# Stick-breaking attention: heads skewed by one more step, a third work tile, a smaller mask product, two modulation products moved

### Which function is being tuned?

```python
def stick_breaking_attention(h, w_qkv, w_o):
    qkv = (h @ w_qkv).reshape(B, S, 3, SB_HEADS, SB_HEAD_DIM)
    ...
    for blk in range(S // Q_BLOCK):              # two blocks of 128 queries
        t0 = blk * Q_BLOCK
        L = t0 + Q_BLOCK
        z = jnp.einsum('bhqd,bhkd->bhqk', q[:, :, t0:L], k[:, :, :L])
        mask = s_idx[None, :] < t_idx[:, None]
        log_keep = jnp.where(mask, jax.nn.log_sigmoid(-z), 0.0)
        later = lax.cumsum(log_keep, axis=3, reverse=True) - log_keep
        w = jnp.where(mask, jnp.exp(jax.nn.log_sigmoid(z) + later), 0.0)
        outs.append(jnp.einsum('bhqk,bhkd->bhqd', w, v[:, :, :L]))
    ...
    return o @ w_o
```

### What was edited?

The work tiles become three. On TensorE the sums of a head are now issued two heads behind its scores and the value product four heads behind; ScalarE's second Exp follows two heads behind and its copy of the result four. VectorE does the three operations of the current head first and adds the previous head's sums after them. The 0/1 mask product covers the first and the last 128 of the 384 columns; the middle ones, where the mask is 1, are left. The last two modulation products of the value slabs leave their place ahead of the stage and follow VectorE's fourth turn (`h == 3`). ScalarE's table load moves ahead of its last copy of the values. The output product waits for two heads at each of its first eight chunks instead of for all sixteen at its start.

```diff
-        sb_z = view(6144, 2, 3, 384)
+        sb_z = view(6144, 3, 3, 384)
@@ ScalarE, the value slabs
+                        if last and p == 1 and s.arg["heads"] == SB_H:
+                            act.preload_act_table_set("natural_log_exp_and_others")
@@ ScalarE, the stage
-                act.preload_act_table_set("natural_log_exp_and_others")
-                for h in range(SB_H + 2):
+                for h in range(SB_H + 4):
...
-                        wait_up(act, st_sp, 3 * (h - 1))
-                        if h >= 2:
-                            act.wait_ge(st_r, h - 1)
+                        wait_up(act, st_r, h - 2)
...
-                    if 1 <= h <= SB_H:
-                        k = h - 1
+                    if 2 <= h < SB_H + 2:
+                        k = h - 2
                         act.wait_ge(st_v, k + 1)
...
-                    if h >= 2:
-                        k = h - 2
+                    if h >= 4:
+                        k = h - 4
@@ VectorE, the value slabs
-                        mods(s, b, p, is_first, last)
+                        if not (s.arg["heads"] == SB_H and last and p == 1):
+                            mods(s, b, p, is_first, last)
@@ VectorE, the stage
+                for h in range(SB_H + 4):
+                    if h < SB_H:
+                        z, w, zm = pb[0][:, h % 2, 0:384], sb_z[:, h % 3, 0, :], sb_z[:, h % 3, 1, :]
+                        dve.wait_ge(st_ln, h + 1)
+                        wait_up(dve, st_w, h - 2)
+                        nc.vector.tensor_tensor(zm, z, masks[:, 384:768], ALU.add).then_inc(st_sp, 1)
+                        nc.vector.scalar_tensor_tensor(out=w, in0=z, scalar=0.0, in1=w, op0=ALU.max, op1=ALU.add)\
+                            .then_inc(st_sp, 1)
+                        dve.wait_ge(st_sp, 3 * h + 2)
+                        nc.vector.tensor_tensor(edges(w), edges(w), edges(masks[:, 0:384]), ALU.mult).then_inc(st_sp, 1)
                     if 1 <= h <= SB_H:
                         k = h - 1
                         dve.wait_ge(st_r, k + 1)
-                        nc.vector.tensor_tensor(sb_z[:, k % 2, 1, :], pb[1][:, k % 2, 0:384], sb_z[:, k % 2, 1, :],
+                        nc.vector.tensor_tensor(sb_z[:, k % 3, 1, :], pb[1][:, k % 2, 0:384], sb_z[:, k % 3, 1, :],
                                                 ALU.add).then_inc(st_v, 1)
...
-                    if h >= 2:
-                        k = h - 2
+                    if h >= 4:
+                        k = h - 4
...
+                    if h == 3:
+                        mods(sv, sv.bodies - 1, 1, False, True)
@@ TensorE, the output product
-                        pe.wait_ge(st_lo, SB_H)
...
+                                pe.wait_ge(st_lo, 2 * k + 2)
@@ TensorE, the stage
-                        wait_up(pe, st_sp, 3 * (h - 1))
+                        wait_up(pe, st_sp, 3 * h - 4)
...
-                    if 1 <= h <= SB_H:
-                        k = h - 1
+                    if 2 <= h < SB_H + 2:
+                        k = h - 2
                         pe.wait_ge(st_sp, 3 * (k + 1))
...
-                    if h >= 2:
-                        k = h - 2
+                    if h >= 4:
+                        k = h - 4
                         pe.wait_ge(st_w, k + 1)
```

More of the change, by code:

```diff
@@ L330, in build @@
         l_i, l_t = e_plain[:, 0, RC:2 * RC, :], e_plain[:, 1, RC:2 * RC, :]
-        assert free0 + 4096 <= 11392 and 8320 + 2 * RC * P <= 11392 and 6144 + 2304 <= 11392
+        assert free0 + 4096 <= 11392 and 8320 + 2 * RC * P <= 11392 and 6144 + 3456 <= 11392
         mod_first = [e_plain[:, e, DC * k:DC * (k + 1), :].rearrange("p a b -> p (a b)")
@@ L979, in do_stick @@
             def do_stick(n):
-                act.preload_act_table_set("natural_log_exp_and_others")
-                for h in range(SB_H + 2):
+                for h in range(SB_H + 4):
                     if h < SB_H:
                         act.wait_ge(st_z, h + 1)
-                        z, w = pb[0][:, h % 2, 0:384], sb_z[:, h % 2, 0, :]
-                        wait_up(act, st_sp, 3 * (h - 1))
-                        if h >= 2:
-                            act.wait_ge(st_r, h - 1)
+                        z, w = pb[0][:, h % 2, 0:384], sb_z[:, h % 3, 0, :]
+                        wait_up(act, st_r, h - 2)
                         link(nc.scalar.activation(w, z, ACT.Abs))
@@ L991, in do_stick @@
                         nc.scalar.activation(w, w, ACT.Ln, bias=1.0).then_inc(st_ln, 1)
-                    if 1 <= h <= SB_H:
-                        k = h - 1
+                    if 2 <= h < SB_H + 2:
+                        k = h - 2
                         act.wait_ge(st_v, k + 1)
-                        nc.scalar.activation(sb_z[:, k % 2, 2, :], sb_z[:, k % 2, 1, :], ACT.Exp).then_inc(st_w, 1)
-                    if h >= 2:
-                        k = h - 2
+                        nc.scalar.activation(sb_z[:, k % 3, 2, :], sb_z[:, k % 3, 1, :], ACT.Exp).then_inc(st_w, 1)
+                    if h >= 4:
+                        k = h - 4
                         r = HD * (k % 2)
@@ L1684, in do_stick @@
             def do_stick(n):
+                edges = lambda v: v.rearrange("p (b c) -> p b c", b=3)[:, 0:3:2, :]
+                sv = next(s for what, s in plan if what == "slabs" and s.kind == "v" and s.arg["heads"] == SB_H)
                 dve.wait_ge(masks_in, 16)
-                for h in range(SB_H + 2):
-                    if 1 <= h <= SB_H:
-                        k = h - 1
-                        dve.wait_ge(st_r, k + 1)
-                        nc.vector.tensor_tensor(sb_z[:, k % 2, 1, :], pb[1][:, k % 2, 0:384], sb_z[:, k % 2, 1, :],
-                                                ALU.add).then_inc(st_v, 1)
+                for h in range(SB_H + 4):
                     if h < SB_H:
-                        z, w, zm = pb[0][:, h % 2, 0:384], sb_z[:, h % 2, 0, :], sb_z[:, h % 2, 1, :]
+                        z, w, zm = pb[0][:, h % 2, 0:384], sb_z[:, h % 3, 0, :], sb_z[:, h % 3, 1, :]
                         dve.wait_ge(st_ln, h + 1)
-                        wait_up(dve, st_w, h - 1)
+                        wait_up(dve, st_w, h - 2)
                         nc.vector.tensor_tensor(zm, z, masks[:, 384:768], ALU.add).then_inc(st_sp, 1)
@@ L1701, in do_stick @@
                         dve.wait_ge(st_sp, 3 * h + 2)
-                        nc.vector.tensor_tensor(w, w, masks[:, 0:384], ALU.mult).then_inc(st_sp, 1)
-                    if h >= 2:
-                        k = h - 2
+                        nc.vector.tensor_tensor(edges(w), edges(w), edges(masks[:, 0:384]), ALU.mult).then_inc(st_sp, 1)
+                    if 1 <= h <= SB_H:
+                        k = h - 1
+                        dve.wait_ge(st_r, k + 1)
+                        nc.vector.tensor_tensor(sb_z[:, k % 3, 1, :], pb[1][:, k % 2, 0:384], sb_z[:, k % 3, 1, :],
+                                                ALU.add).then_inc(st_v, 1)
+                    if h >= 4:
+                        k = h - 4
                         r = HD * (k % 2)
@@ L1877, in operands_ready @@
             def operands_ready(s, b, p, is_first):
-                if s.kind == "out" and p == 0 and is_first:
-                    if s.arg["kind"] == "b":
-                        pe.wait_ge(st_lo, SB_H)
                 if s.kind == "down" and p == 0 and is_first:
@@ L1932, in half @@
                                 pe.wait_ge(gm_lo, gm_done[id(s)] - DC + k + 1)
+                            if s.kind == "out" and s.arg["kind"] == "b":
+                                pe.wait_ge(st_lo, 2 * k + 2)
                         if s is after_lru and is_first and p == 0:
@@ L2192, in do_stick @@
                             .then_inc(st_z, 1)
-                    if 1 <= h <= SB_H:
-                        k = h - 1
+                    if 2 <= h < SB_H + 2:
+                        k = h - 2
                         pe.wait_ge(st_sp, 3 * (k + 1))
                         wait_up(pe, st_v, k - 1)
-                        w, o = sb_z[:, k % 2, 0, :], pb[1][:, k % 2, :]
+                        w, o = sb_z[:, k % 3, 0, :], pb[1][:, k % 2, :]
                         nc.tensor.matmul(o[:, 256:384], table("ntri"), w[:, 256:384], start=True, stop=True)
@@ L2208, in do_stick @@
                         wait_up(pe, st_lo, k - 1)
-                        v, w = dst["sbv"], sb_z[:, k % 2, 2, :]
+                        v, w = dst["sbv"], sb_z[:, k % 3, 2, :]
                         v0, v1 = v[:, 0, HD * k:HD * (k + 1)], v[:, 1, HD * k:HD * (k + 1)]
```

### What did one profiled run look like?

One profiled execution on the slowest core, in us unless ns is written; L12 is line 12 of the kernel. 1 busy time (PEld: TensorE's weight loads), 2 busy tenths in 40 slices (PEclk: granted clock), 3 DMA queues, 4 the chain that ended last, 5 costly groups with the idle time before them and its releaser, 6 DMA issues.

```text
span 2380.1 us, 49731 instructions
## 1 busy us (share of the span) xinstructions
PE 2235.1 (94%) x18210; PEld 2154.4 (91%) x18210; DVE 1856.4 (78%) x3258; ACT 1320.9 (55%) x2140; POOL 120.4 (5%) x231
## 2 busy tenths in 40 slices
PE   7899999989899998799999999988999999989998
PEld 5798899978899998788999999987999999989998
DVE  4786776689789977987998878766877877878655
ACT  3365655536766554476664644646644644686443
POOL 0100000000000000000000001010001000000000
PEclk9999999999999999999999999989999999999999
DMA  8736666554347766434687677670677687735654
GB/s 342 263 139 209 221 241 206 171 199 154 121 156 271 261 236 211 139 134 143 215 280 256 222 280 265 215 254 19 212 273 272 214 285 266 243 120 165 230 167 131
DMA packets 150408, 499.83 MB, mean 210 GB/s; under 512 B 17392, under 2 KB 21616, under 8 KB 148720
## 3 DMA queue, kind: packets, MB, share of 16 engines
q1 hardware_dynamic: 113360, 374.01, 45.0%
q0 software_dynamic: 32544, 119.55, 15.5%
q10 hardware_dynamic: 4352, 4.20, 0.6%
HBM read 496.65 MB, written 1.05 MB: 209 GB/s over the span
## 4 chain that ended last, share of the span: by engine, by line
PE 67%; DVE 17%; ACT 6%; DMA 6%; issue 5%; ACTq 0%; DVEq 0%; POOL 0%; POOLq 0%; SPq 0%
PE bank_pair L1804 20%; PE bank_pair L1805 20%; PE bank_pair L1806 20%; DMA modraw<-in_w_mod 5%; DVE w_lo L1100 4%; DVE arena L1380 3%; ACT w_hi L588 2%; PE ps_o L1817 1%; DVE h_lo L1261 1%; DVE modraw L1128 1%; DVE small L1454 1%; ACT arena L814 1%; DVE arena L1627 1%; PE ps_o L2175 0%; DVE arena L1513 0%
## 5 line engine op out<-in xcount | busy, mean ns | idle before, releaser
L1100 DVE TENSOR_TENSOR w_lo<-raw,w_hi 128x1024 fp32r<-128x1024 f32 (+2 forms) x764 | 840.3, 1115 | 220.6 <-ACT w_hi L588 217.0
L588 ACT ACTIVATE w_hi<-raw 128x1024 fp32r<-128x1024 f32 (+2 forms) x764 | 730.2, 969 | 420.3 <-PE bank_pair L1806 299.0
L1804 PE MATMUL bank_pair<-h_hi,w_hi 128*128 128x256 f32 x3056 | 878.8, 288 | 24.5 <-DVE w_lo L1100 17.2
L1805 PE MATMUL bank_pair<-h_lo,w_hi 128*128 128x256 f32 x3056 | 867.7, 284 | 0.0
L1806 PE MATMUL bank_pair<-h_hi,w_lo 128*128 128x256 f32 x3056 | 867.3, 284 | 0.0
L1804 PEld LDWEIGHTS bank_pair<-h_hi,w_hi 128*128 128x128 f32 x3056 | 589.2, 193 | 47.7 <-issue 25.3
L1804 PE MATMUL bank_pair<-e_both,w_hi 128*128 128x256 f32 (+1 forms) x2064 | 594.5, 288 | 30.3 <-DVE e_both L1740 13.1
L1805 PEld LDWEIGHTS bank_pair<-h_lo,w_hi 128*128 128x128 f32 x3056 | 589.7, 193 | 0.3
L1806 PEld LDWEIGHTS bank_pair<-h_hi,w_lo 128*128 128x128 f32 x3056 | 589.4, 193 | 0.0
L1805 PE MATMUL bank_pair<-e_both,w_hi 128*128 128x256 f32 (+1 forms) x2064 | 588.4, 285 | 0.0
L1806 PE MATMUL bank_pair<-e_both,w_lo 128*128 128x256 f32 (+1 forms) x2064 | 588.2, 285 | 0.0
(11 more groups left out here) (257 smaller groups left out, 2087.1 us busy)
## 6 DMA issues: line engine op xcount, KB each, us to landing
modraw<-in_w_mod POOLq DMA_DIRECT2D x224, 512.0 KB, 5.1
raw<-in_w_gu SPq DMA_DIRECT2D x176, 512.0 KB, 4.5
raw<-in_w_up SPq DMA_DIRECT2D x132, 512.0 KB, 5.1
raw<-in_w_gate SPq DMA_DIRECT2D x48, 512.0 KB, 3.7
raw<-in_w_dn SPq DMA_DIRECT2D x64, 384.0 KB, 4.6
raw<-in_w_dn SPq DMA_DIRECT2D x64, 320.0 KB, 3.3
raw<-in_w_down SPq DMA_DIRECT2D x48, 384.0 KB, 5.0
raw<-in_w_down SPq DMA_DIRECT2D x48, 320.0 KB, 3.4
```

What stands on the lines that cost most here:

```text
L588: nc.scalar.activation(w_hi[:, p, HALF * f:HALF * f + w], raw[:, p, HALF * f:HALF * f + w], ACT.Copy)\
L1100: nc.vector.tensor_tensor(w_lo[:, p, at], raw[:, p, HALF * f:HALF * f + w], w_hi[:, p, at].bitcast(F32), ALU.subtract).then_inc(lo_ready, 1)
L1804: nc.tensor.matmul(out, l[0], r[0], start=start, stop=False)
L1805: nc.tensor.matmul(out, l[0], r[1], start=False, stop=False)
```

### What were the times without the change?

| | before |
|---|---|
| median of 3 runs | 2383.51 us (2383.34 to 2385.82) |
| the profiled execution | 2381.76 us, span 2380.1 us |
| PE busy | 2235.1 us (94%) |
| DVE busy | 1856.4 us (78%) |
| ACT busy | 1320.9 us (55%) |
| the stick-breaking stage | from about 1590.6 to 1656.4 us of the span |

### Faster or slower?

About level: a run takes 0.49% less time than it did.

The changed kernel takes 2371.02 us (median of 7 runs, 2366.32 to 2375.24) against 2383.51 us (7 runs, 2377.29 to 2394.69). The medians are 12.5 us apart. The ratio of the runs is 0.9951, with a 95% interval of 0.9934 to 0.9968; on 2383.51 us that is 11.7 us faster, between 7.6 and 15.7 us.

The account below looks back on a forecast made before the run. No engine is full; TensorE waits for VectorE in almost every head. Gains 3.8 + 6.4 + 1 + 0.9 less costs 1.3 and 1 make 9.8 us, rounded up to 11: 2372.5 us, range 2366.5 to 2377.5.

Parts of the forecast that it names:

- the pace of the heads at full clock: Sixteen-head stage: TensorE would set about 2.75 us a head instead of 3.33 us, gaining 0.58 us each.
- The number of fast heads: Sixteen-head stage: some 11 heads at full clock would gain 0.58 us each, 6.4 us together.
- The opening: Start of the stage: without two modulation products ahead, VectorE could start near 1593.1 instead of 1596.92, gaining 3.8 us.
- The slow stretch: Heads at half clock after the early idle time: TensorE fills sooner, counted as 1 us gained.
- The cost of the moved products: Behind the third head: the modulation products take 2.5 us, half hidden while TensorE runs at half clock; 1.3 us charged.
- The tail: End of the stage: output product starts behind its first two heads, gaining 0.9 us; about 1 us charged for extra fill.
- The mask product: VectorE's work in each head: shrinking it to two thirds of its columns keeps VectorE below TensorE's pace of 2.75 us.
- its rounding to 11 us: Whole stage: the summed gain of 9.8 us was raised to 11 us because the half-clock part may also be shorter.
- The danger named: Whole stage: clock stays at half for all sixteen heads, 5.05 us each; stage about 81 us, kernel 2398 us; slower given 0.03.

### Why the prediction came out right, and where its steps missed

The forecast was 2372.5 us; measured were 2371.02 us. The main cause of the gain is the one it named first in size: the pace of the heads at full clock, which fell from 3.33 to 2.73 us a head and gave 5.35 of the 11.59 us by which the stage became shorter. The stage runs here from the first score product to the first output product. The cause is shown by two runs. With the longer skew, the third tile and VectorE's new order, but the modulation products, mask product, table load and output wait left as they were, the kernel took 2373.74 us against 2383.88 us, ratio 0.9965 (0.9949 to 0.9981), and its heads came every 2.73 us. With everything changed but VectorE's order put back, it took 2384.85 us, ratio 1.0007 (0.9993 to 1.0022), and its heads came every 3.59 us.

The loop that set the pace before, in the timeline of that kernel, with the addition of the sums (line 1690), the mask addition (1697), the softplus (1699), the mask product (1702), the sums (2199) and the next scores (2190):

```profile
1616.81 0.56 DVE L1690 TENSOR_TENSOR arena<-bank_pair,arena 128x384 f32<-128x384 f32 x1 [0.92 <-PE bank_pair L2202]
1617.28 0.55 DVE L1697 TENSOR_TENSOR arena<-bank_pair,bias 128x384 f32<-128x384 f32 x1
1617.50 0.70 PE L2190 MATMUL bank_pair<-arena 64*128 64x256 f32 x2
1617.75 0.55 DVE L1699 SCALAR_TENSOR_TENSOR arena<-bank_pair,arena 128x384 f32<-128x384 f32 x1
1618.33 0.56 DVE L1702 TENSOR_TENSOR arena<-arena,bias 128x384 f32<-128x384 f32 x1
1618.94 0.49 PE L2199 MATMUL bank_pair<-arena,tab 128*128 128x128 f32 x2 [0.52 <-DVE arena L1702]
...
1620.83 0.70 PE L2190 MATMUL bank_pair<-arena 64*128 64x256 f32 x2
1622.27 0.49 PE L2199 MATMUL bank_pair<-arena,tab 128*128 128x128 f32 x2 [0.53 <-DVE arena L1702]
```

- **Why the pace was 3.33 us.** The kernel before went round one loop a head: sums on TensorE, their addition on VectorE, then in VectorE's fixed order the mask addition, softplus and mask product of the next head, and only then that head's sums. From sums to sums it took 3.33 us (1618.94 to 1622.27), with a wait of 0.52 us ahead of them. The forecast put the pace down to a wait of 0.60 us; that wait stands in a head of 3.41 us (1614.09 to 1617.50), but the 3.33 us and the wait for VectorE's mask product were right. Now the next head's three operations come before the addition, and the sums are used a head later. TensorE sets the pace with its 2.73 us; 2.75 us was forecast. The third tile was not separated from the longer skew: a run with the skew on two tiles was not tried, nor one with the new order and the old skew.
- **The number of fast heads: mis-sized.** The forecast counted 11 heads at full clock, 6.4 us. Before, the clock was back with the fifth head's score (1611.36 us), and 11 heads followed, the first of them without a wait; after, it was back only with the seventh (1612.99 us). From the seventh head's score to the sixteenth's are nine heads, which took 29.96 us before and 24.61 us after: 5.35 us.
- **The opening.** Taking two products out from ahead of the stage, to behind VectorE's fourth turn in it, was to gain 3.8 us; VectorE's first mask addition moved from 6.27 to 2.74 us behind the first score product, 3.5 us.
- **The slow stretch: mis-sized, and its reason wrong.** This is the stretch in which the clock is at half after the idle time of the opening. The forecast gave it 1 us because TensorE fills sooner, and rounded its sum up because the stretch might also get shorter. It did not get shorter: 17.0 us before, 17.1 us after. The work inside moved, and the piece from the first mask addition to the seventh head's score fell by 2.49 us (20.58 to 18.09). With the skew, tiles and order alone it fell by 4.25 us, to 16.33 us: by the seventh head's score the longer skew has issued the sums of one head and the value products of two heads fewer, which come in the tail instead. In that run TensorE spent 4.2 us of the stretch idle (from 1588.3 to 1592.5); in the changed kernel it was at work 0.4 us after the clock fell. So part of what the opening gave came back as work at half clock: against that run the opening was 4.1 us shorter (6.88 to 2.74), but the piece up to the seventh head's score 1.8 us longer (16.33 to 18.09).
- **The cost of the moved products: mis-sized.** 1.3 us were charged; none was measured. In the changed kernel they ran from 1607.29 to 1609.57, and TensorE was busy without a gap in all windows from 1597 to 1637. That is not for the slow clock alone: in a run of the changed kernel with the mask product over all 384 columns the second one fell at full clock, and TensorE did not wait either. In the old order the same move is paid for: with the products and the table load moved alone, TensorE waited 2.18 us behind them, the clock fell again, and the kernel took 2381.52 us, no difference that can be told (ratio 0.999, 0.9976 to 1.0004).
- **The tail.** The longer skew was to cost 1 us and the output product's earlier start to return 0.9 us. From the last score to the first output product the kernel with the skew, tiles and order alone took 9.71 us against 8.93 us before, a cost of 0.8 us; the whole change took 8.71 us, 1.0 us back.
- **The mask product.** It was said to keep VectorE below the pace. That was not needed: in one run with all 384 columns the heads also came every 2.73 us.

The stage adds up: 3.53 (opening) + 2.49 (up to the seventh head) + 5.35 (nine heads) + 0.22 (tail) = 11.59 us, against 65.74 - 54.15 = 11.59 us. That the ratio of the runs gives 11.7 us is in part luck, as its interval runs from 7.6 to 15.7 us and the stage itself came out 2.2 us shorter in the run with the mask product over all columns, where the clock was back after 13.6 us. The forecast's own sum of 9.8 us was 1.8 us too low: it charged 1.3 us too much for the products and gave 1.5 us too little to the slow stretch and 0.3 us too little to the tail; against that it gave 1.1 us too much to the pace and 0.3 us too much to the opening. So its sum came near because misses of both signs met, and its rounding to 11 us was right for another reason than the one given. The danger named, a clock at half through the whole stage, did not come.

### What carries over to other kernels?

When no engine of a pipeline is full, follow the chain of waits once round a head and write down which instruction closes the loop; here the fixed order of one engine did, and changing that order with one more step of slack took the pace down to the busiest engine's own time. Side work is free only where the skew has slack for it: the same two products cost a 2.18 us wait in the old order and none in the new one. Once an engine sets the pace, trimming another one's instruction buys nothing in the pace: with the mask product at 0.56 us in place of 0.43 us, the heads still came every 2.73 us.

### What did the runs show of the hardware that was not expected?

TensorE stayed at half clock through 16 us of gapless work. In the changed kernel the windows from 1596 to 1612 us show it busy throughout and the granted clock at 0.50, and the clock rose only at 1612.7 us. An opening of almost the same length (2.62 and 2.74 us) gave 13.6 us at half in the run of the changed kernel with the mask product over all columns and 17.1 us in the changed kernel itself, a difference of 2.2 us in the stage. The wait of 2.18 us in the run with the products moved alone was followed by half clock once more, for 6.8 us.

The Trainium skill (TensorE: Matmul & The Clock Gate, "What's actually happening") calls the throttled state the default and says that activity releases it; the fall within the 2.88 us of idle time in the changed kernel's opening agrees, while the rise came there 17.1 us after the fall, behind work without a gap.
